# Layer step on 8 cores: the retained states and the new keys and values are stored from SyncE's queue, behind the last weight chunk

### What does this kernel compute?

```
mod  = silu(c) @ w_ada + b_ada                      # 6 vectors of 2048
proj = (x*(1+scale1)+shift1) @ w_in                 # q,k,v of 8 heads, forget logits, retention q,k,v,g of 8 heads, gates
A    = softmax attention with forget gates (cache + new keys)
B    = retention: S_new = gamma^C * S + sum_j w_j k_j v_j^T ; out = (q k^T * decay) v + q S
x    = LN(ALPHA*x + gate1*((sigmoid(gA)*(oA@w_pa) + sigmoid(gB)*(oB@w_pb)) @ w_o))
x    = LN(ALPHA*x + gate2*((gelu(conv3(a))*b) @ w_down)),  a, b = u2 @ w_up
```

### What does the change do?

The eight states of the prompt are kept in one tile of 128x8x128, 4 KB a partition in place of two buffers of 512 B each. The eight stores of single heads and the three others leave GpSimd's program. SyncE issues four stores in their place, after the last chunk and ahead of the store of `conv`: all eight prompt states in one DMA (rows of 512 B in HBM), `state`, `kv_own` and `lf`. ScalarE no longer waits for a buffer.

```diff
-    state_p = [place(f"state_p{q}", [P, DH]) for q in range(2)]
+    state_p = place("state_p", [P, H, DH])
...
@@ sync, after the loop over the chunks
+            is_b_taken(sp, "ret_out", H - 1)
+            sp.dma_start(a["ret_prompt"].rearrange("h p d -> p h d"), state_p[:]).then_inc(kept_out, 16)
+            is_b_taken(sp, "ret_state", H - 1)
+            sp.dma_start(a["ret_sample"], state[:]).then_inc(kept_out, 16)
+            sp.wait_ge(own_kept, 2 * H)
+            sp.dma_start(a["kv_new"], kv_own[:]).then_inc(kept_out, 16)
+            sp.wait_ge(lf_ready, 1)
+            sp.dma_start(a["lf"], lf[:]).then_inc(kept_out, 16)
             sp.wait_ge(conv_kept, 2 * NFF)
             sp.dma_start(a["conv"], conv_out[:]).then_inc(out_done, 16)
             for s, made in ((Y_DVE, y_made), (Y_POOL, y_made_2)):
                 sp.wait_ge(made, 1)
                 sp.dma_start(a["y"][:, s, :], r[:, s, :]).then_inc(out_done, 16)
-            for q in range(2):
-                sp.wait_ge(state_out[q], 16 * (H // 2))
-            sp.wait_ge(kept_out, 3 * 16)
+            sp.wait_ge(kept_out, 4 * 16)
             sp.wait_ge(out_done, 3 * 16)
...
@@ gpsimd
-                elif what == "ret_out":
-                    h = e[1]
-                    is_b_taken(pool, "ret_out", h)
-                    settle(pool)
-                    pool.dma_start(a["ret_prompt"][h, :, :], state_p[h % 2][:]).then_inc(state_out[h % 2], 16)
-                elif what == "attend" and e[1] == H - 1:
-                    pool.wait_ge(own_kept, 2 * H)
-                    is_b_taken(pool, "ret_state", H - 1)
-                    settle(pool)
-                    pool.dma_start(a["kv_new"], kv_own[:]).then_inc(kept_out, 16)
-                    pool.dma_start(a["ret_sample"], state[:]).then_inc(kept_out, 16)
-                    pool.wait_ge(lf_ready, 1)
-                    pool.dma_start(a["lf"], lf[:]).then_inc(kept_out, 16)
...
@@ scalar, "ret_out"
-                    if h >= 2:
-                        act.wait_ge(state_out[h % 2], 16 * (h // 2))
                     copy(o_ret[:, h, :], WORK_B[:, 0:R])
-                    copy(state_p[h % 2][:], WORK_B[:, 64:64 + DH]).then_inc(b_taken, 1)
+                    copy(state_p[:, h, :], WORK_B[:, 64:64 + DH]).then_inc(b_taken, 1)
```

More of the change, by code:

```diff
@@ L418, in build @@
             sem(n) for n in ("max_made", "neg_made", "exp_made", "inv_made", "probs_made"))
-        state_out = [sem("state_out0"), sem("state_out1")]
         sq_made, o_rstd, ob_step, ob_made = (sem(n) for n in ("sq_made", "o_rstd", "ob_step", "ob_made"))
```

### Where does the old version spend its time?

The page is one execution under the profiler, slowest core; times in us unless marked ns, Lnnn a source line. Parts: engine busy times, 40 slices in busy tenths (PEclk is TensorE's granted clock), DMA queues, the critical chain, the costliest instruction groups (busy, mean ns, idle before and its releaser), DMA issues.

```text
span 1173.1 us, 12231 instructions; the slowest of 8 cores (1164.9 to 1173.1 us)
## 1 busy us (share of the span) xinstructions
PE 943.9 (80%) x4926; PEld 413.2 (35%) x4926; DVE 183.6 (16%) x370; ACT 181.9 (16%) x357; POOL 144.6 (12%) x286
## 2 busy tenths in 40 slices
PE   5567779999999999999997667777777767776775
PEld 0015146566566666766641112111111111111112
DVE  0001112222233233223221103000000000000003
ACT  0001122322223222322220001100000000000001
POOL 3110221010101010111212000210011101110111
PEclk9888989999999999999999999999999999999999
DMA  8999999999999999999999999999999999999993
GB/s 251 334 319 331 326 328 323 329 323 331 325 320 337 328 324 327 316 321 299 325 323 318 329 333 325 328 327 325 335 323 324 339 323 325 331 332 329 323 332 121
DMA packets 103017, 374.33 MB, mean 319 GB/s; under 512 B 11922, under 2 KB 12494, under 8 KB 102706
## 3 DMA queue, kind: packets, MB, share of 16 engines
q1 hardware_dynamic: 101330, 369.22, 96.7%
q0 software_dynamic: 1632, 4.34, 1.2%
HBM read 371.67 MB, written 1.84 MB: 318 GB/s over the span
## 4 chain that ended last, share of the span: by engine, by line
DMA 58%; PE 39%; DVE 1%; SPq 1%; ACT 1%; issue 0%; POOL 0%; POOLq 0%; DVEq 0%; ACTq 0%
DMA raw<-in_w 58%; PE bank L1141 36%; PE bank L1250 1%; PE bank L1147 1%; SPq L503 1%; DVE w_lo L900 0%; ACT w_hi L736 0%; PE bank L1342 0%; DVE r L900 0%; DVE added L953 0%; ACT k_swap L736 0%; POOL r L564 0%; POOLq L383 0%; ACT q_swap L736 0%; DVE gated L900 0%
## 5 line engine op out<-in xcount | busy, mean ns | idle before, releaser
L1141 PE MATMUL bank<-raw,rows 128*64 128x512 f32 x1152 | 301.4, 619 | 83.6 <-DMA raw<-in_w 82.9
L1141 PE MATMUL bank<-raw,c_silu_of 128*32 128x512 f32 x768 | 162.7, 632 | 50.9 <-DMA raw<-in_w 50.6
L1141 PE MATMUL bank<-u_lo,w_hi 128*128 128x266 f32 x512 | 154.6, 302 | 15.0 <-DVE w_lo L900 15.0
L1141 PEld LDWEIGHTS bank<-raw,rows 128*64 128x64 f32 x1152 | 62.8, 136 | 268.5 <-DMA raw<-in_w 201.8
L1141 PE MATMUL bank<-u_hi,w_lo 128*128 128x266 f32 x512 | 149.3, 292 | 0.0
L1141 PE MATMUL bank<-u_hi,w_hi 128*128 128x266 f32 x512 | 148.9, 291 | 0.0
L736 ACT ACTIVATE row_buf<-bank 128x512 f32<-128x512 f32 x76 | 45.3, 596 | 526.5 <-PE bank L1141 526.5
L1141 PE MATMUL bank<-raw,hidden 128*64 128x512 f32 x352 | 94.7, 620 | 39.2 <-DMA raw<-in_w 38.8
L1141 PEld LDWEIGHTS bank<-u_lo,w_hi 128*128 128x128 f32 x512 | 99.6, 194 | 58.3 <-issue 50.9
L900 DVE TENSOR_TENSOR w_lo<-raw,w_hi 128x1024 fp32r<-128x1024 f32 x64 | 81.8, 1289 | 237.8 <-ACT w_hi L736 237.5
L953 DVE TENSOR_REDUCE added<-bank 128x168 f32<-128x336 f32 x41 | 20.8, 507 | 519.5 <-PE bank L1250 519.4
(11 more groups left out here) (229 smaller groups left out, 511.6 us busy)
## 6 DMA issues: line engine op xcount, KB each, us to landing
raw<-in_w SPq DMA_DIRECT2D x696, 512.0 KB, 18.6
x<-in_x SPq DMA_DIRECT2D x1, 2128.0 KB, 22.9
consts<-in_consts SPq DMA_DIRECT2D x1, 1106.5 KB, 22.2
state<-in_state POOLq DMA_DIRECT2D x1, 512.0 KB, 11.5
out_ret_prompt<-state_p POOLq DMA_DIRECT2D x8, 64.0 KB, 6.2
out_ret_sample<-state POOLq DMA_DIRECT2D x1, 512.0 KB, 9.4
few<-in_few SPq DMA_DIRECT2D x1, 427.2 KB
out_kv_new<-kv_own POOLq DMA_DIRECT2D x1, 336.0 KB, 7.9
```

Source lines behind the costliest of these rows:

```text
L1141: return nc.tensor.matmul(out, lhsT, rhs, start=start, stop=stop, skip_group_check=True)
```

### How fast was the old version?

| | us |
|---|---|
| median of 3 runs | 1176.58 (1176.4 to 1177.92) |
| the profiled execution | 1175.39 |
| span of its slowest core (core 1) | 1173.1 |
| spans of the other cores | 1164.9 to 1171.9 |
| TensorE busy on core 1 | 943.9 (80%) |
| packets of SP's DMA queue, as a share of the 16 DMA engines' span | 96.7% |

### What was predicted before the run?

TensorE was taken to set the pace up to 602 us, the weight stream from there on. Terms 3.5+0.2-0 = 3.7 us off 1175.39 gave 1171.7; the runs' median lies 1.19 us higher, so 1172.9, range 1170.5 to 1176.8.

### Faster or slower?

Faster: a run takes 0.52% less time than it did.

The ratio of the changed kernel's time to that of the kernel before is 0.9948, with a 95% interval of 0.9927 to 0.9969: 6.1 us less, between 3.6 and 8.6. Runs in which one die was slowed at a lower granted clock are left out, here (four of eight of the changed kernel, one of eight before) and in all that follows, where two runs with a smaller loss of clock on one die (0.94 to 0.96) are also left out of the mean spans. The medians of the others are 1171.07 and 1176.58 us, a difference of 5.5; the forecast was 3.7 less and 1172.9 us. The profiled execution took 1170.93 us, its slowest core 1168.9, where before they were 1175.39 and 1173.1: 4.2 us less in the span. The mean span of the eight cores went from 1170.5 to 1166.6.

What follows compares the result with a forecast made beforehand.

Steps and rivals of the forecast that it cites:

- Where the stream and TensorE take over from each other: At about 602 us the critical chain turns from TensorE to weight DMAs; after the change still between 600 and 620.
- the dip: At 535 to 550 us the weight queue runs short: DMA share 0.93, 271 GB/s; savings before it only lengthen idling.
- One sign that was named: In the profile after the change, the last weight chunk was to land near 1155.5 us.
- The early stores: Six `ret_prompt` stores before 535 us: removing them saves nothing; a rival (7%) had them save 1.2 us too.
- The burst: Last head's stores, issued at 601.95 to 605 us, 0.946 MB: removing them saves 3.5 us, 2.88 by bytes.
- the seventh store: The `ret_prompt` store at 565.23 us, 0.066 MB: removing it saves 0.2 us at the stream's steady rate.
- The cost at the end: Four stores added behind the last chunk, 1.405 MB, cost 0; a rival (28%) had 0.9 us, gaining only 2.2.
- The time left over: After the added stores have gone, 4.3 to 11 us were to remain of the 11 us tail before `y` is issued.
- The forecast of `conv`'s issue: On SyncE after four more issues, `ret_prompt`'s taking 1.2 to 9.7 us: `conv` issued between 1148 and 1157 us.
- the prediction's drain: Behind the last chunk the added stores take 4.3 us by bytes to 6.7 us by pieces; slower rival 17.3 us (5%).
- The size: Whole kernel: 3.7 us off the profiled execution, median 1172.9 us; a gain of 2.9 to 4.5 us had 60%.

Runs made afterwards that it cites:

- the late stores on GpSimd: Against the kernel before, the four stores issued by GpSimd ahead of its wait for the last norm, at 1114 us: ratio 1.0012, mean span +1.7 us.
- the two others: The change run again unaltered, and once more on a third chip, each against the kernel before: ratio 0.9958 both times, mean span -3.4 and -4.0 us.
- the stores at the seam: Against the kernel before, the four stores issued by SyncE in the middle of the weight stream, about 620 us: ratio 1.0013, mean span +1.2 us.

### Why was the prediction right, point by point?

**Where the stream and TensorE take over from each other.** Held. The part up to 602 kept its length to 1 us, the dip its 271 GB/s, and the chain turns at 612, inside the forecast 600 to 620. One sign that was named does not follow from the prediction's own rows: it has the last chunk land near 1155.5, but the earlier trace rows have it at 1153, which less 3.7 is 1149.3, and it landed at 1148.96.

**The early stores are worth nothing.** Held: the prompt states alone bring 0.2 +- 0.6 us (forecast 0.4), and 0.79 MB, twice the bytes of the six early stores, can be added there for nothing.

**The burst, 3.5 us.** Held: the other three stores alone bring 3.6 +- 0.8 us, and 20 us of weights at 328 GB/s stand where 5.41 MB had gone. The excess over the bytes is less certain. The bytes alone, 2.9 and 0.2 for the seventh store, are as near to the measured 3.4 as the forecast 3.7 is. It showed at the middle value wherever such traffic was put into the stream: 1.405 MB cost 4.9 and 5.4 us for 4.3 by bytes, 0.79 MB 3.7 for 2.4. Clear of its bounds it is only in the late stores on GpSimd (5.4 +- 0.7), and in the others it lies at their edge. Why it costs more than its bytes was not settled; the runs show a rate that rises to 353 GB/s while the stores go and falls to 293 behind them.

**The cost at the end, 0.** Held within the bounds: no stores at all are faster by 0.3 +- 0.7 us. The time left over was written as 4.3 to 11 us; 11 less a drain of 4.3 to 6.7 is 4.3 to 6.7. The forecast of `conv`'s issue, 1148 to 1157, came out at 1153.07 by luck, as this step was wrong: up to 9.7 us were put down to the issue of `ret_prompt`, with its 1024 pieces, but it was issued in 2.08 us, and the store behind it was held for 9.94. The stores began later than the prediction's drain and went faster, up to 394 GB/s, so that all was out 7 us before `y`. The rule of the Trainium skill ("DMA: Bandwidth & Descriptors", Specifications) that rows of 512 B go at full rate is not contradicted: with nothing beside them the stores and `y` went at 274 to 402 GB/s, and the whole drain cost 4.7 us for 4.3 by bytes.

**The size.** 3.7 us were forecast. In the first comparison it was 5.5 (6.1 by the ratio, at the least 3.6), in the two others 4.2 and 5.0 in the medians, 3.4 and 4.0 in the mean span of the cores. The forecast's term is right for the mean span; the time itself moved by some 0.3 us more outside the spans: the time less the longest span was 2.17 us before and 1.89 in the change, 1.85 without any stores, on the same chip. That part was not foreseen. The record ties it to GpSimd: it was 1.85 to 1.93 us in every kernel in which GpSimd stores nothing, and 2.03 to 2.23 in every one in which it stores. Why is open. The rest of the 5.5 is within what the runs of one chip leave uncertain.

### What carries over to other kernels?

Where a stream of weights and an engine take turns in setting the pace, look for the last place at which the stream's queue runs short: traffic ahead of it is free up to the idle time there, traffic behind it costs its bytes and perhaps some more, whichever queue it is on. A store that nobody waits for belongs behind the last load in the same queue, under the tail of small steps; on another queue it goes ahead of loads that were asked for earlier, however late it is issued. The same map of the stretches says where loads can be put for nothing.

### What did the runs show of the hardware that I had not expected?

SyncE was held for 9.94 us in the issue of a 512 KB store that stood behind 17 chunks and a store of 1024 pieces, while no instruction that it waited for was late; at the seam it was 11.96 us. The store of 1024 pieces is what it takes. With the prompt states alone at the end, the 88 KB store of `conv` came next behind them and was held for 10.98 us. With the other three alone, behind the same weights, `ret_sample` was issued in 1.58 us and none of the four stores took longer. Behind `y`, where no weights were left in the queue, `ret_sample` took 0.70 us behind the same 1024 pieces. So it takes both: the many pieces, and a queue full of chunks ahead of them. At the end of this kernel that was harmless. In the middle of the stream no chunk can be asked for in such a time; no run shows a price for that, as the stores at the seam cost no more than those on GpSimd's queue (4.9 and 5.4 us).

Stores of 1.4 MB and `y`, with nothing beside them, go at 274 to 402 GB/s in single microseconds. From 1156 to 1161 that is 321 in the mean, about the 328 of the weight stream.
